# Last output projection: high and low activations in one 512-wide matmul for one strip, and two last slabs issued by token parts

## The chip, the cores and the metric

The kernel runs on one core of a Trainium2 chip. The metric is the device time of one execution in microseconds (us), lower is better. All times of engines below come from one profiled execution.

## What is computed

The reference is one inference step of a two-layer backbone over 384 tokens (128 context tokens and 256 latent tokens) of width 2048. What matters here is its end, the output projection of the odd layer and the normalisation that follows:

```python
D_MODEL = 2048; SEQ = 128; DEC_SEQ = 256; E_C = 4096
def odd_mixer(h, w_in, conv_w, conv_b, ln_g, ln_b, w_out):
    ...
    return (u * jax.nn.silu(g)) @ w_out              # (tokens, 4096) @ (4096, 2048)

    for l in range(DEPTH):
        ...
        y_p = layernorm(ALPHA * y_p + gt_c * o_p, ln_g[l], ln_b[l])   # context tokens
        y_s = layernorm(ALPHA * y_s + gt_s * o_s, ln_g[l], ln_b[l])   # latent tokens
```

## The kernel before

Everything is held transposed: a tile is 128 channels (partitions) by `T` = 384 tokens, `TC` = 128 context tokens in columns 0 to 127 and `TL` = 256 latent tokens behind them. `x` holds the 16 residual tiles (`KD` = 16). The activations of the last projection have 4096 channels, `KE` = 32 tiles.

Matmuls run in the type fp32r, and precision is made up by splitting. Each weight is cut into a high part `w_hi` (made by ScalarE) and a low part `w_lo` (VectorE or GpSimd, L396), each activation into `o_hi` and `o_lo`. A product is the sum of three matmuls, all 384 columns wide and accumulated in one PSUM bank: `w_hi` with `o_hi` (L500), `w_hi` with `o_lo` (L501), `w_lo` with `o_hi` (L502). The function `slab` issues them for one slab of weights, 8 blocks `t` of 128x128, so 24 matmuls, and counts the semaphore `slab_used` up with its last one.

The output projection (`out_projection`, phase `OUT1` for the odd layer) makes the 16 output tiles in four bodies `i`. A body is a quarter: four strips `s` (one output tile each, accumulated in PSUM banks `STRIP[0..3]`) by four parts `q` of the 32 input tiles, 16 slabs, in the order that `OUT_SLABS` gives: part 0 of strips 0 to 3, part 1 of strips 0 to 3, and so on. So slab `k` of a body is strip `k % 4`, part `k // 4`; strip 1 has slabs 1, 5, 9 and 13, and the two last slabs of the kernel are 14 (strip 2) and 15 (strip 3).

When the last slab of a strip is counted, VectorE adds the strip into its residual tile, scaled by the gate `mod`, in two instructions (L1217: latent columns, then context columns, since their gates differ). ScalarE then squares the tile (L856), GpSimd adds tile and square to `total` and `energy` (L1482, L1485). After its last slab TensorE sums `total`, `energy`, the last tile and its square over the partitions with one-column matmuls in full F32 (L646 in `token_columns`), VectorE makes mean and variance, TensorE spreads them (L652), and VectorE, GpSimd and ScalarE normalise the 16 tiles, which SyncE stores. PSUM bank 4 (`B_V`) isn't used by the last projection.

Full F32 matmuls (L604, L605, L606, L620, L622 in the attention, L646 here) show two records per matmul in the trace, fp32r matmuls one. All engines' programs are written out by hand; nothing schedules at run time but the semaphores.

Of the kernel before, what the change touches and what calls it, by code (L numbers as in the profile page):

```python
# [5 lines left out]
ALU = mybir.AluOpType  # L6
# [3 lines left out]
F32R = mybir.dt.float32r  # L10
# [4 lines left out]
KD = D // P  # L15
TC, TL = 128, 256
T = TC + TL
E_MIX = 4096
KE = E_MIX // P
# [13 lines left out]
SLAB_K = 8  # L33
# [141 lines left out]
OUT1 = Phase(ODD, 4, OUT_SLABS)  # L175
# [42 lines left out]
def program(nc, xT, w_ada, w_in_even, w_out_even, w_in_odd, w_out_odd, params, conf_w, rpb,  # L218
            cache_k, cache_v, mask, ident, yT, new_k, new_v):
    ctx = ExitStack()  # L220
    with ctx:
# [3 lines left out]
        def arena(name, nbytes):  # L225

            whole = sb(name, [nbytes // 4])
            return nc.sbuf_base - nbytes, whole

        def placed(name, shape, dt, offset):  # L230
            return nc.alloc_sbuf_tensor_at(name, [P] + shape, dt, offset=offset)


        x = sb("x", [KD, T])


        at, _ = arena("input_or_high", KE * T * 4)
        h_hi = placed("h_hi", [KD, T], F32R, at)
        h_lo = placed("h_lo", [KD, T], F32R, at + KD * T * 4)
        o_hi = placed("o_hi", [KE, T], F32R, at)  # L240

        at, _ = arena("mixed", KE * T * 4)
        o = placed("o", [KE, T], F32, at)
        o_lo = placed("o_lo", [KE, T], F32R, at)
        maps = [placed(f"map{m}", [2, CHUNK], F32, at + m * 8 * CHUNK) for m in range(MAP_RING)]
        raw = [sb(f"raw{s}", [SLAB_K, P]) for s in range(RING)]
        raw_flat = [r[:].rearrange("p t n -> p (t n)") for r in raw]
# [10 lines left out]
        mod = sb("mod", [6, KD, 2])  # L258
# [47 lines left out]
        at = base  # L306
# [24 lines left out]
        def slot_of(ph, k):  # L331
            return FIRST_SLOTS[k] if ph is FIRST and k < FIRST.nw else ph.w(0, k) % RING
# [146 lines left out]
        def _(pe):  # L479
# [4 lines left out]
            def slab(ph, i, k, hi, lo, blocks_ready=None, t0=0, t1=SLAB_K):  # L484

                s, q = ph.weights[k]
                b, value = ph.bank(i, s)
                out = (strip_of(ph, s) if ph is FIRST else STRIP[b])[:, 0:T]
                slot = slot_of(ph, k)
                odd, ready = ph.low(i, k)  # L490
                if t0 == 0:
                    if q == 0 and not (ph is FIRST and s in (CG_, XIN_)):
                        pe.wait_ge(bank_free[b], value)
                    pe.wait_ge(lo_ready[odd], ready)
                for t in range(t0, t1):
                    kk = q * SLAB_K + t
                    last = q == ph.parts - 1 and t == SLAB_K - 1
                    if blocks_ready:
                        pe.wait_ge(blocks_ready[0], blocks_ready[1] + kk + 1)
                    pe.matmul(out, w_hi[slot][:, t, :], hi[:, kk, :], start=(kk == 0), stop=False)  # L500
                    pe.matmul(out, w_hi[slot][:, t, :], lo[:, kk, :], start=False, stop=False)  # L501
                    mm = pe.matmul(out, w_lo[slot][:, t, :], hi[:, kk, :], start=False, stop=last)  # L502
                if t1 == SLAB_K:
                    mm.then_inc(slab_used, 1)


            def map_slots(j, a, q):

                if q == 0 and (j or a):
                    pe.wait_ge(rows_out, 2 * j + a)  # L510
                first = MAPS.index((j, a, q))
                for n in (first, first + 1):
                    pe.wait_ge(map_landed[n % MAP_RING], 16 * (n // MAP_RING + 1))
                for g in range(4):
                    kk, n = 2 * q + g, first + g // 2
                    mm = pe.matmul(bank[B_S1][32 * g:32 * g + 32, 0:CHUNK], cond[:, kk, :],  # L516
                                   maps[n % MAP_RING][:, g % 2, :], start=(q == 0), stop=(q == PARTS - 2))
                    if g % 2:
                        mm.then_inc(map_used, 1)
# [113 lines left out]
            def out_projection(ph, layer):  # L633
                for i in range(ph.bodies):
                    for k in range(ph.nw):
                        slab(ph, i, k, o_hi, o_lo, (osplit_ready, KE * layer) if i == 0 and k % 4 == 0 else None)
                        if i == 1 and k == 2:
                            pe.wait_ge(z_added, 4 * layer + 1)
                            pivot_sum(x[:, 0, :])
                        if not layer and i == ph.bodies - 1 and k == 11:  # L640
                            turn_late()
                token_moments(2 * layer, x, KD * layer)
# [313 lines left out]
        def _(dve):  # L956
            steps = Steps()

            def step(ins):

                ins.then_inc(dve_step, 1)
                dve.wait_ge(dve_step, steps.passed())
# [208 lines left out]
            def out_projection(ph, layer):  # L1171
                def advance(n):

                    k = n - 3
                    if k >= SLAB_K:
                        split_mixed(layer, k)

                def body(i, first, last):
                    for pair in range(8):
                        if not layer and 1 <= pair < 5:  # L1180
                            late_product(i, pair - 1)
                        if not (last and pair == 7):
                            split_low(ph, i, pair + 1)
                        if first and layer:
                            odd_step(PAIRS_ODD + pair)
                        elif first:
                            for n in STEPS_OF.get(pair, ()):
                                advance(n)
                        if not layer and i == ph.bodies - 1 and pair == 6:
                            sum_late()  # L1190
                        if i == 0 and pair == 5:
                            for t in range(4):
                                if layer:
                                    dve.wait_ge(x_ready, t + 1)
                                dve.tensor_scalar(x[:, t, :], x[:, t, :], ALPHA, None, ALU.mult).then_inc(x_scaled, 1)
                            if not layer:
                                next_modulation()
                        if i == 1 and pair == 2:
                            dve.wait_ge(pivot_ready, 2 * layer + 1)
                            step(dve.tensor_scalar(bank[B_S0][:, 0:T], bank[B_S1][:, 0:T], 1.0 / P, None, ALU.mult))  # L1200
                            for t in range(4):
                                dve.wait_ge(z_added, 4 * layer + t + 1)
                                dve.tensor_tensor(x[:, t, :], x[:, t, :], bank[B_S0][:, 0:T], ALU.subtract)\
                                   .then_inc(z_ready, 1)
                        if i == 1 and pair in (3, 4, 5):
                            for t in range(4 * pair - 8, 4 * pair - 4):
                                if layer:
                                    dve.wait_ge(x_ready, t + 1)
                                dve.scalar_tensor_tensor(x[:, t, :], x[:, t, :], ALPHA, bank[B_S0][:, 0:T],
                                                         ALU.mult, ALU.subtract).then_inc(x_scaled, 1)  # L1210
                        for s in {6: (0, 1), 7: (2, 3)}.get(pair, ()):
                            t = 4 * i + s
                            dve.wait_ge(slab_used, ph.used(i, s))
                            dve.wait_ge(x_scaled, KD * layer + t + 1)
                            for c, (a, b) in reversed(tuple(enumerate(((0, TC), (TC, T))))):
# [410 lines left out]
```

## Time and profile before

| | us |
|---|---|
| median of 3 runs | 2606.24 |
| lowest and highest | 2606.22, 2608.06 |
| span of the profiled execution, first to last instruction | 2604.9 |
| TensorE busy in the span | 2556.4 (98%) |
| TensorE weight loads busy | 2502.8 (96%) |
| VectorE busy | 1758.3 (67%) |
| ScalarE busy | 953.7 (37%) |
| GpSimd busy | 893.2 (34%) |

No time of its own is reported for the profiled execution beside its span; the median of the runs lies 1.34 us above that span. Matmuls are pipelined and overlap in the records, so what one costs is the distance from its start to the next one's start, not its length. Loads of weights (PEld) run beside the matmul before them.

### The profile page before, as it was taken

The numbers are of one execution on the slowest core, as the hardware profiler recorded it, in microseconds if no ns is written. First come the engines' busy times: TensorE is split into PE (matmuls) and PEld (weight loads), VectorE is DVE, ScalarE is ACT, GpSimd is POOL, SyncE is SP. The second block draws the span as 40 slices with busy tenths as digits, with TensorE's granted clock in tenths as the row PEclk, the third lists the DMA queues.
The fourth block names the chain that finished last, engine by engine and source line by source line (L and its number), as shares of the span: only waits on it lengthen the run. The fifth ranks groups of instructions, "written<-read, shape, count | busy, mean of one in ns | idle before, by whom it ended". The sixth has DMA issues, their size and how long they took to land.

```text
span 2604.9 us, 40295 instructions
## 1 busy us (share of the span) xinstructions
PE 2556.4 (98%) x14798; PEld 2502.8 (96%) x14798; DVE 1758.3 (67%) x2783; ACT 953.7 (37%) x1248; POOL 893.2 (34%) x588
## 2 busy tenths in 40 slices
PE   7999999999999999999999999999999999999997
PEld 3699999999999999999999999999999999999997
DVE  2367676667767666767543379999999999484223
ACT  1233333333333333334322264433333333463223
POOL 0020000000000000000244476666666666573444
PEclk9999999999999999999999999999999999999998
DMA  9885555555655555554444433433334443563332
GB/s 389 323 226 177 190 177 179 181 182 185 201 185 183 177 171 191 177 178 159 146 142 141 142 116 128 136 134 132 130 130 134 136 132 130 172 212 127 124 130 89
DMA packets 129645, 436.10 MB, mean 167 GB/s; under 512 B 16240, under 2 KB 26736, under 8 KB 129536
## 3 DMA queue, kind: packets, MB, share of 16 engines
q1 hardware_dynamic: 114912, 409.23, 46.6%
q0 software_dynamic: 5408, 12.81, 2.0%
q10 hardware_dynamic: 9216, 12.59, 1.5%
q8 instruction: 70, 1.15, 0.2%
q14 instruction: 39, 0.32, 0.0%
HBM read 423.03 MB, written 15.18 MB: 168 GB/s over the span
## 4 chain that ended last, share of the span: by engine, by line
PE 91%; DMA 3%; DVE 3%; issue 1%; ACT 1%; POOL 1%; SPq 0%; ACTq 0%; DVEq 0%; POOLq 0%
PE bank L500 29%; PE bank L501 29%; PE bank L502 29%; DMA map<-in_w_ada_dram 2%; DMA raw<-in_w_ada_dram 1%; PE bank L516 1%; PE bank L622 1%; DVE o_lo L1147 1%; DVE w_lo L396 1%; PE bank L604 1%; PE bank L558 1%; DVE x L1295 0%; PE bank L613 0%; ACT w_hi L740 0%; POOL w_lo L396 0%
## 5 line engine op out<-in xcount | busy, mean ns | idle before, releaser
L500 PE MATMUL bank<-h_hi,w_hi 128*128 128x384 f32 x3543 | 1196.0, 338 | 2.2 <-DVE h_lo L990 2.2
L502 PE MATMUL bank<-h_hi,w_lo 128*128 128x384 f32 x3543 | 1185.1, 334 | 0.0
L501 PE MATMUL bank<-h_lo,w_hi 128*128 128x384 f32 x3543 | 1184.7, 334 | 0.0
L740 ACT ACTIVATE w_hi<-raw 128x1024 fp32r<-128x1024 f32 x572 | 593.0, 1057 | 804.0 <-PE bank L502 712.6
L396 POOL TENSOR_TENSOR w_lo<-raw,w_hi 128x1024 fp32r<-128x1024 f32 x247 | 603.7, 2461 | 554.2 <-ACT w_hi L740 552.0
L500 PEld LDWEIGHTS bank<-h_hi,w_hi 128*128 128x128 f32 x3543 | 665.8, 188 | 20.7 <-issue 16.4
L501 PEld LDWEIGHTS bank<-h_lo,w_hi 128*128 128x128 f32 x3543 | 666.1, 188 | 0.7
L502 PEld LDWEIGHTS bank<-h_hi,w_lo 128*128 128x128 f32 x3543 | 665.5, 188 | 0.0
L396 DVE TENSOR_TENSOR w_lo<-raw,w_hi 128x1024 fp32r<-128x1024 f32 x325 | 398.4, 1239 | 367.4 <-ACT w_hi L740 351.9
L1371 DVE SCALAR_TENSOR_TENSOR bank<-up,cw,bank 128x399 f32<-128x399 f32 x896 | 487.0, 626 | 0.0
L500 PE MATMUL bank<-o_hi,w_hi 128*128 128x384 f32 x1024 | 344.0, 336 | 4.3 <-DVE o_lo L1147 4.3
L501 PE MATMUL bank<-o_lo,w_hi 128*128 128x384 f32 x1024 | 342.8, 335 | 0.0
L502 PE MATMUL bank<-o_hi,w_lo 128*128 128x384 f32 x1024 | 342.8, 335 | 0.0
L1051 DVE SCALAR_TENSOR_TENSOR part<-raw,cond,part 128x512 f32<-128x512 f32 x450 | 322.9, 778 | 21.9 <-DMA raw<-in_w_ada_dram 21.8
L500 PEld LDWEIGHTS bank<-o_hi,w_hi 128*128 128x128 f32 x1024 | 192.8, 188 | 5.9 <-DVE o_lo L1147 5.5
L501 PEld LDWEIGHTS bank<-o_lo,w_hi 128*128 128x128 f32 x1024 | 192.6, 188 | 0.3
L502 PEld LDWEIGHTS bank<-o_hi,w_lo 128*128 128x128 f32 x1024 | 192.8, 188 | 0.0
L1458 POOL DMA_DIRECT2D out_new_v_dram<-vk x16 | 9.2, 576 | 461.0 <-ACT vk L787 461.0
L1443 POOL DMA_DIRECT2D kcT<-in_cache_k_dram x16 | 8.6, 540 | 428.8 <-DVE o L1129 404.3
L1368 DVE SCALAR_TENSOR_TENSOR bank<-up,cw,pivot 128x128 f32<-128x128 f32 x64 | 102.5, 1645 | 0.0
L1217 DVE SCALAR_TENSOR_TENSOR x<-bank,mod,x 128x256 f32<-128x256 f32 x64 | 23.8, 413 | 111.1 <-PE bank L502 111.1
L896 ACT ACTIVATE sig<-bank 128x384 f32<-128x384 f32 x32 | 15.7, 492 | 195.5 <-PE bank L502 195.5
(186 smaller groups left out, 1484.4 us busy)
## 6 DMA issues: line engine op xcount, KB each, us to landing
raw<-in_w_in_even_dram SPq DMA_DIRECT2D x256, 512.0 KB, 4.1
raw<-in_w_in_odd_dram SPq DMA_DIRECT2D x192, 512.0 KB, 3.3
raw<-in_w_ada_dram SPq DMA_DIRECT2D x120, 512.0 KB, 4.2
map<-in_w_ada_dram SPq DMA_DIRECT2D x64, 512.0 KB, 12.2
raw<-in_w_out_even_dram SPq DMA_DIRECT2D x64, 512.0 KB, 3.5
raw<-in_w_out_odd_dram SPq DMA_DIRECT2D x64, 512.0 KB, 3.3
gates<-sg ACTq DMA_DIRECT2D x32, 192.0 KB, 2.3
lg<-gates ACTq DMA_DIRECT2D x32, 192.0 KB, 4.1
```

Of the source, the lines that this page charges most:

```text
L396: eng.tensor_tensor(w_lo[mine][:], raw[slot][:], w_hi[mine][:].bitcast(F32), ALU.subtract)\
L500: pe.matmul(out, w_hi[slot][:, t, :], hi[:, kk, :], start=(kk == 0), stop=False)
L501: pe.matmul(out, w_hi[slot][:, t, :], lo[:, kk, :], start=False, stop=False)
L502: mm = pe.matmul(out, w_lo[slot][:, t, :], hi[:, kk, :], start=False, stop=last)
L516: mm = pe.matmul(bank[B_S1][32 * g:32 * g + 32, 0:CHUNK], cond[:, kk, :], maps[n % MAP_RING][:, g % 2, :], start=(q == 0), stop=(q == PART ...
L558: ins = pe.transpose(bank[B_S0 + n // 4][:, n % 4 * P:(n % 4 + 1) * P], part[:, n % 2, n // 2 * P:(n // 2 + 1) * P], eye)
L604: pe.matmul(bank[b][:, 0:TL], q_tile, kT[:, TC:T], start=True, stop=True)
L622: mm = pe.matmul(bank[B_V][:, TC:T], v, probT[:, 2 * j:2 * j + 2, :].rearrange("p a b -> p (a b)"), start=(j == 0), stop=(j == 2))
L740: act.activation(w_hi[mine][:], raw[slot][:], ACT.Copy).then_inc(hi_ready, 1)
L1051: ins = dve.scalar_tensor_tensor(to, w, by, to, ALU.mult, ALU.add)
L1368: ins = dve.scalar_tensor_tensor(a[:, a0 + z:b0 + z], src[:, a0 + z:b0 + z], wt, pivot[:, a0:b0], ALU.mult, ALU.subtract)
L1371: ins = dve.scalar_tensor_tensor(a, src, wt, a, ALU.mult, ALU.add)
```

## The change

Only the last quarter (`i == 3`) of the last projection is touched.

Memory: `o_hi` and `o_lo` lie at the addresses that they had, but are now two halves of one tensor `o_both`, so that one access pattern can run over both.

Strip 1 (slabs 1, 5, 9, 13) is issued by `both_streams`: for each block, `w_hi` meets the latent columns of high and low in one matmul of 2 x 256 = 512 columns (into the two halves of `STRIP[1]`), `w_hi` meets the context columns of both in one of 2 x 128 = 256 (into the two halves of bank `B_V`), and `w_lo` meets the high latent columns (256) and the high context columns (128) in one matmul each. High and low sums now lie side by side, so VectorE adds each half in turn: four instructions for the strip instead of two.

Slabs 14 and 15 are issued by `by_tokens`: the three products of all 8 blocks for one part of the tokens, then for the other part. Slab 14 is cut into 192 and 192 columns, slab 15 into 256 (latent) and 128 (context). `slab_used` is still counted once, at the end.

```diff
         h_lo = placed("h_lo", [KD, T], F32R, at + KD * T * 4)
-        o_hi = placed("o_hi", [KE, T], F32R, at)
+        o_both = placed("o_both", [2, KE, T], F32R, at)
+        o_hi, o_lo = (o_both[:, n] for n in range(2))
...
-        o_lo = placed("o_lo", [KE, T], F32R, at)
+        assert at == whole_at + KE * T * 4
...
+            def by_tokens(k, hi, lo, cuts):
+
+                s, q = OUT1.weights[k]
+                b, value = OUT1.bank(3, s)
+                slot = slot_of(OUT1, k)
+                odd, ready = OUT1.low(3, k)
+                pe.wait_ge(lo_ready[odd], ready)
+                for n, (a0, b0) in enumerate(cuts):
+                    out = STRIP[b][:, a0:b0]
+                    for t in range(SLAB_K):
+                        kk, last = q * SLAB_K + t, n and t == SLAB_K - 1
+                        pe.matmul(out, w_hi[slot][:, t, :], hi[:, kk, a0:b0], start=False, stop=False)
+                        pe.matmul(out, w_hi[slot][:, t, :], lo[:, kk, a0:b0], start=False, stop=False)
+                        mm = pe.matmul(out, w_lo[slot][:, t, :], hi[:, kk, a0:b0], start=False, stop=bool(last))
+                mm.then_inc(slab_used, 1)
+
+            def both_streams(k):
...
+                if q == 0:
+                    pe.wait_ge(bank_free[b], value)
+                pe.wait_ge(lo_ready[odd], ready)
+                for t in range(SLAB_K):
+                    kk = q * SLAB_K + t
+                    first, last = kk == 0, kk == KE - 1
+                    latent, context = o_both[:, :, kk, TC:T], o_both[:, :, kk, 0:TC]
+                    pe.matmul(STRIP[b][:].rearrange("p (a b) -> p a b", a=2), w_hi[slot][:, t, :], latent,
+                              start=first, stop=False)
+                    pe.matmul(bank[B_V][:, 0:2 * TC].rearrange("p (a b) -> p a b", a=2), w_hi[slot][:, t, :], context,
+                              start=first, stop=False)
+                    pe.matmul(STRIP[b][:, 0:TL], w_lo[slot][:, t, :], o_hi[:, kk, TC:T], start=False, stop=last)
+                    mm = pe.matmul(bank[B_V][:, 0:TC], w_lo[slot][:, t, :], o_hi[:, kk, 0:TC], start=False, stop=last)
+                mm.then_inc(slab_used, 1)
...
+                        if layer and i == ph.bodies - 1 and ph.weights[k][0] == 1:
+                            both_streams(k)
+                            continue
+                        if layer and i == ph.bodies - 1 and k == ph.nw - 2:
+                            by_tokens(k, o_hi, o_lo, ((T // 2, T), (0, T // 2)))
+                            continue
+                        if layer and i == ph.bodies - 1 and k == ph.nw - 1:
+                            by_tokens(k, o_hi, o_lo, ((TC, T), (0, TC)))
+                            continue
...
+                            ends = layer and i == ph.bodies - 1
                             dve.wait_ge(slab_used, ph.used(i, s))
                             dve.wait_ge(x_scaled, KD * layer + t + 1)
+                            if ends and s == 1:
+                                for c, src in ((1, STRIP[s][:, TL:2 * TL]), (0, bank[B_V][:, TC:2 * TC])):
...
+                                    ins = dve.scalar_tensor_tensor(x[:, t, a:b], src, g, x[:, t, a:b], ALU.mult, ALU.add)
+                                step(ins)
+                                for c, src in ((1, STRIP[s][:, 0:TL]), (0, bank[B_V][:, 0:TC])):
...
+                                ins.then_inc(z_ready, 1)
```

On TensorE, at the first block of strip 1 in the last quarter, the program had these rows before (output and inputs, then partitions by columns; the names are those of the text):

```order
L500 MATMUL bank<-o_hi,w_hi 128x384
L501 MATMUL bank<-o_lo,w_hi 128x384
L502 MATMUL bank<-o_hi,w_lo 128x384
L500 MATMUL bank<-o_hi,w_hi 128x384
L501 MATMUL bank<-o_lo,w_hi 128x384
L502 MATMUL bank<-o_hi,w_lo 128x384
```

In the changed kernel (its lines 502 to 504 are the old 500 to 502, and both halves carry the name `o_both`) the same place, from the last block of slab 0 on, reads:

```order
L502 MATMUL bank<-o_both,w_hi 128x384
L503 MATMUL bank<-o_both,w_hi 128x384
L504 MATMUL bank<-o_both,w_lo 128x384
L538 MATMUL bank<-o_both,w_hi 128x512
L540 MATMUL bank<-o_both,w_hi 128x256
L542 MATMUL bank<-o_both,w_lo 128x256
L543 MATMUL bank<-o_both,w_lo 128x128
L538 MATMUL bank<-o_both,w_hi 128x512
```

A block of strip 1 goes from three matmuls to four, with the same 1152 columns; this stands 32 times.

On TensorE, where slab 14 ends and slab 15 begins, in the changed kernel:

```order
L520 MATMUL bank<-o_both,w_hi 128x192
L521 MATMUL bank<-o_both,w_hi 128x192
L522 MATMUL bank<-o_both,w_lo 128x192
L520 MATMUL bank<-o_both,w_hi 128x256
L521 MATMUL bank<-o_both,w_hi 128x256
L522 MATMUL bank<-o_both,w_lo 128x256
```

Before, both slabs were 24 rows of 384 columns each. Now slab 14 is 48 rows of 192 columns, slab 15 is 24 rows of 256 and then 24 of 128. TensorE has 80 matmuls more in all: 32 in strip 1 and 24 in each of the two slabs.

On VectorE, at the end of the last quarter, before the moments, the changed kernel has these rows (L1280 is the old L1217; the four rows of L1268 and L1273 are strip 1, and in before two rows of L1217 stood in their place):

```order
L1280 SCALAR_TENSOR_TENSOR x<-bank,mod,x 128x256
L1280 SCALAR_TENSOR_TENSOR x<-bank,mod,x 128x128
L1268 SCALAR_TENSOR_TENSOR x<-bank,mod,x 128x256
L1268 SCALAR_TENSOR_TENSOR x<-bank,mod,x 128x128
L1273 SCALAR_TENSOR_TENSOR x<-bank,mod,x 128x256
L1273 SCALAR_TENSOR_TENSOR x<-bank,mod,x 128x128
L1280 SCALAR_TENSOR_TENSOR x<-bank,mod,x 128x256
L1280 SCALAR_TENSOR_TENSOR x<-bank,mod,x 128x128
```

Two rows are added. The programs of ScalarE, GpSimd and SyncE are what they were.

## Rows read from the trace of the kernel before

**Rows 1.** Page, busy us, share of span, instructions; then TensorE's clock in 40 slices

```profile
PE 2556.4 (98%) x14798; PEld 2502.8 (96%) x14798; DVE 1758.3 (67%) x2783; ACT 953.7 (37%) x1248; POOL 893.2 (34%) x588
...
PEclk9999999999999999999999999999999999999998
```

**Rows 2.** Page, the chain that ended last, by engine, share of the span

```profile
PE 91%; DMA 3%; DVE 3%; issue 1%; ACT 1%; POOL 1%; SPq 0%; ACTq 0%; DVEq 0%; POOLq 0%
```

**Rows 3.** Timeline, last part: start us, length us, engine, line, out<-in, count, [idle, releaser]

```profile
2570.01 1.06 ACT L740 ACTIVATE w_hi<-raw 128x1024 fp32r<-128x1024 f32 x1 [3.10 <-PE bank L502]
2571.14 2.40 POOL L396 TENSOR_TENSOR w_lo<-raw,w_hi 128x1024 fp32r<-128x1024 f32 x1 [5.92 <-ACT w_hi L740]
2574.11 0.74 DVE L1217 SCALAR_TENSOR_TENSOR x<-bank,mod,x 128x256 f32<-128x256 f32 x2 [5.94 <-PE bank L502]
...
2578.27 0.74 DVE L1217 SCALAR_TENSOR_TENSOR x<-bank,mod,x 128x256 f32<-128x256 f32 x2 [3.42 <-PE bank L502]
2579.04 0.52 ACT L856 ACTIVATE square<-x 128x384 f32<-128x384 f32 x1 [3.63 <-DVE x L1217]
2579.09 1.02 POOL L1482 TENSOR_TENSOR total<-total,x 128x384 f32<-128x384 f32 x1 [2.17 <-DVE x L1217]
2580.06 1.01 POOL L1485 TENSOR_TENSOR energy<-energy,square 128x384 f32<-128x384 f32 x1
...
2582.43 0.74 DVE L1217 SCALAR_TENSOR_TENSOR x<-bank,mod,x 128x256 f32<-128x256 f32 x2 [3.42 <-PE bank L502]
```

**Rows 4.** Timeline of TensorE matmuls, from the last 384-wide one to the end

```profile
2586.21 0.34 PE L502 MATMUL bank<-o_hi,w_lo 128*128 128x384 f32 x1
2586.39 0.72 PE L646 MATMUL bank<-ones,total 128*128 128x1 f32 x6
2586.98 0.81 PE L646 MATMUL bank<-ones,energy 128*128 128x1 f32 x6
2587.65 0.81 PE L646 MATMUL bank<-ones,x 128*128 128x1 f32 x6
2588.32 0.81 PE L646 MATMUL bank<-ones,square 128*128 128x1 f32 x6
2588.99 0.52 PE L652 MATMUL bank<-eye,rstd 128*128 128x128 f32 x3
```

**Rows 5.** Timeline of TensorE, steady state: first and last of 58 starts without a gap

```profile
2439.75 0.33 PE L500 MATMUL bank<-o_hi,w_hi 128*128 128x384 f32 x1
...
2449.63 0.33 PE L500 MATMUL bank<-o_hi,w_hi 128*128 128x384 f32 x1
```

**Rows 6.** Timeline of TensorE, attention of head 15: full F32 records, 128 and 256 wide

```profile
1228.28 0.38 PE L620 MATMUL bank<-probT,vk 128*128 128x128 f32 x2
1228.50 1.03 PE L622 MATMUL bank<-probT,vk 128*128 128x256 f32 x4
1229.36 0.59 PE L622 MATMUL bank<-probT,cv 128*128 128x256 f32 x2
```

**Rows 7.** Weight loads by form: count, busy us, mean ns of one, idle before

```profile
L501 PEld LDWEIGHTS bank<-o_lo,w_hi 128*128 128x128 f32 x1024 | 192.6, 188 | 0.3
...
L622 PEld LDWEIGHTS bank<-probT,cv 128*128 128x128 f32 x32 | 6.1, 190 | 0.8
...
L646 PEld LDWEIGHTS bank<-ones,total 128*128 128x128 f32 x12 | 1.6, 190 | 0.0
```

**Rows 8.** Windows: length; busy (count) PE, PEld, DVE, ACT, POOL; clock; DMA share, GB/s

```profile
2578.00:2586.30 8.30, 8.30 (x50) 8.30 (x49) 1.49 (x4) 2.54 (x4) 3.98 (x4) 1.00 0.00 0
2586.30:2590.00 3.70, 3.30 (x30) 3.06 (x29) 1.78 (x7) 0.73 (x2) 0.00 (x0) 0.98 0.01 2
2590.00:2605.00 15.00, 0.81 (x3) 0.41 (x3) 11.99 (x26) 8.60 (x13) 9.72 (x10) 0.50 0.59 210
```

More of the change, by code:

```diff
@@ L237, in program @@
         at, _ = arena("input_or_high", KE * T * 4)
+        whole_at = at
         h_hi = placed("h_hi", [KD, T], F32R, at)
         h_lo = placed("h_lo", [KD, T], F32R, at + KD * T * 4)
-        o_hi = placed("o_hi", [KE, T], F32R, at)
+        o_both = placed("o_both", [2, KE, T], F32R, at)
+        o_hi, o_lo = (o_both[:, n] for n in range(2))
         at, _ = arena("mixed", KE * T * 4)
         o = placed("o", [KE, T], F32, at)
-        o_lo = placed("o_lo", [KE, T], F32R, at)
+        assert at == whole_at + KE * T * 4
         maps = [placed(f"map{m}", [2, CHUNK], F32, at + m * 8 * CHUNK) for m in range(MAP_RING)]
@@ L504, in slab @@
                     mm.then_inc(slab_used, 1)
+            def by_tokens(k, hi, lo, cuts):
[13 more added lines that the diff above has]
+            def both_streams(k):
+                s, q = OUT1.weights[k]
+                b, value = OUT1.bank(3, s)
+                slot = slot_of(OUT1, k)
+                odd, ready = OUT1.low(3, k)
+                if q == 0:
[12 more added lines that the diff above has]
+                mm.then_inc(slab_used, 1)
             def map_slots(j, a, q):
@@ L1212, in body @@
                             t = 4 * i + s
+                            ends = layer and i == ph.bodies - 1
                             dve.wait_ge(slab_used, ph.used(i, s))
                             dve.wait_ge(x_scaled, KD * layer + t + 1)
+                            if ends and s == 1:
+                                for c, src in ((1, STRIP[s][:, TL:2 * TL]), (0, bank[B_V][:, TC:2 * TC])):
+                                    a, b = ((0, TC), (TC, T))[c]
+                                    g = mod[:, 3 * layer + 2, t, c:c + 1]
+                                    ins = dve.scalar_tensor_tensor(x[:, t, a:b], src, g, x[:, t, a:b], ALU.mult, ALU.add)
+                                step(ins)
+                                for c, src in ((1, STRIP[s][:, 0:TL]), (0, bank[B_V][:, 0:TC])):
+                                    a, b = ((0, TC), (TC, T))[c]
+                                    g = mod[:, 3 * layer + 2, t, c:c + 1]
+                                    ins = dve.scalar_tensor_tensor(x[:, t, a:b], src, g, x[:, t, a:b], ALU.mult, ALU.add)
+                                ins.then_inc(z_ready, 1)
+                                dve.wait_ge(z_ready, KD * layer + t + 1)
+                                dve.sem_inc(bank_free[s], 1)
+                                continue
                             for c, (a, b) in reversed(tuple(enumerate(((0, TC), (TC, T))))):
```

## Prediction

> **What bounds the kernel now.** I read the page's first part first: TensorE is busy for 98% of the span, no other engine for more than 67%, and its granted clock is at nine tenths or more in every slice but the last [rows 1]. The chain of work that ended last says the same from the other side: 91% of it lies on TensorE [rows 2]. So I went to the place of the change, the last quarter, in the timeline. VectorE adds a strip 4.16 us after the strip before (2574.11, 2578.27, 2582.43), which is one slab of TensorE, and each time it had been idle for 3.42 us or more and was released by a matmul [rows 3]. Nobody makes TensorE wait there: the last high weights are made at 2570.01 and the last low ones at 2571.14 [rows 3], 15 us before the last slab ends, and the window of the two last slabs shows TensorE and its loads busy for all of its 8.30 us, at full clock (2.4 GHz) [rows 8]. What TensorE's matmuls cost there is added to the end one for one.
>
> **Prices of a matmul.** The quantity that matters is the distance between starts. For the fp32r matmuls of 384 columns it is (2449.63 - 2439.75) / 57 = 173.3 ns [rows 5], so a block of three costs 520 ns and a slab 4.16 us, as the steps of VectorE confirm. At 2.4 GHz, 384 columns take 160 ns, so 13.3 ns are over. No fp32r matmul of another width is in the trace. The nearest narrow ones are full F32. The 24 records of one column at the end take (2588.99 - 2586.39) / 24 = 108 ns each [rows 4]: with one column there is next to nothing to stream, so this is the pace at which blocks of weights can be loaded. The 128-wide records take (1228.50 - 1228.28) / 2 = 110 ns, the 256-wide ones (1229.36 - 1228.50) / 4 = 215 ns [rows 6]. The load of an fp32r matmul lasts as long in the records as that of a full F32 one (188 ns against 190) [rows 7]. I take from this that an fp32r matmul costs the larger of two things: its columns at 2.4 GHz plus 13.3 ns, or 110 ns for the next load of weights, which a narrow matmul no longer hides. That gives 226.7 ns for 512 columns, 120 for 256, 110 for 192 (93.3 without the floor) and 110 for 128 (66.7 without it).
>
> A rule of the Trainium skill bears on this (TensorE: Matmul & The Clock Gate, section "LDWEIGHTS (loading the stationary operand)"): a load takes its 128 columns divided by 1.2 GHz, an estimate of 107 ns, whatever the contraction. The one-column records agree with 108 ns. The same page, section "Back-to-back issue gap", gives other figures for streams of load and matmul, 81 ns at 128 columns and 131 ns at 512. By those the block of strip 1 would get cheaper and the whole change would come out as an estimate of some 1 us faster. The trace speaks against the second figure, since 384 columns already cost 173 ns here.
>
> **The change, part by part.**
> Strip 1, 32 blocks: before 3 x 173.3 = 520 ns. Now 226.7 + 120 + 120 + 110 = 576.7 ns. The columns are the same 1152, nothing is saved by sharing `w_hi`, because a load of weights stands for every matmul in the trace (14798 of each [rows 1]), also where L500 and L501 follow each other with the same block. The difference is 56.7 ns x 32 = +1.82 us.
> Slab 14, 8 blocks: six matmuls of 192 columns, 6 x 110 = 660 ns against 520, so 140 ns x 8 = +1.12 us.
> Slab 15, 8 blocks: 3 x 120 + 3 x 110 = 690 ns against 520, so 170 ns x 8 = +1.36 us.
> Starting a strip's latent columns first brings nothing back: `slab_used` is counted once, behind the last matmul, and VectorE waits for that count as before.
> VectorE's two added instructions cost nothing on the path. They lengthen the addition of strip 1 from 0.74 us to about 1.5 us [rows 3], counting a pair again and a short step between. ScalarE's square (0.52) and GpSimd's two sums (1.02 and 1.01) then end near 2581.9 instead of 2581.1, and they next have work when strip 2 is added, at 2582.43 before and about 1.1 us later now [rows 3]. If that cover were gone, the price would be the added 0.8 us. TensorE reads `total` only behind its last slab [rows 4], so there is more room still.
> The bank `B_V` and the joined tensor `o_both` add no wait: the one wait on `bank_free` at the strip's first slab is the same one, and no other engine uses the bank in this phase. Reading two rows of columns 48 KB apart isn't shown by any row; I take it as free, since it is the same number of columns, and bound it by the rivals below.
> After the last matmul the chain is as before: 24 one-column records, moments, spread, and 15 us of normalising in which TensorE doesn't matter [rows 4, 8]. The last matmul is narrower, so its drain may end up to 0.1 us sooner; I leave this out.
> Sum: 1.82 + 1.12 + 1.36 = +4.30 us. Against the profiled execution's span of 2604.9 us that is 2609.2; its span lies 1.34 us under the median of the runs, so the time is 2606.24 + 4.3 = **2610.5 us**, 0.16% more.
>
> **Bounds of the unknown prices.** Below: if no floor exists, only 80 added matmuls x 13.3 ns = +1.07 us remain, which gives 2607.3. If the 13.3 ns aren't per matmul but grow with the columns (0.451 ns a column), the floor still holds for 104 narrow matmuls (32 + 48 + 24) and the sum is +4.05 us, in effect the same. A floor that adds to the overhead instead of hiding it (123 ns) makes 104 x 13 ns = 1.4 us more, +5.7 us. A true gain would need the 48 changed blocks, 25 us in all, to run 20% faster to show 0.2%; even with all overhead gone (40 ns of each block) they would give 1.9 us, so I all but exclude it.
>
> **Rivals.**
> *Narrow fp32r matmuls run at the full F32 pace.* The trace shows one record per fp32r matmul at 384 columns only. A full F32 matmul has two records, and costs 2 x 110 = 220 ns at 128 columns and 2 x 215 = 430 at 256 [rows 6]; at 192, by the pace of 0.84 ns a column and record, 322. If the single pass is granted only from some width on, and 192 and 128 lie below it, strip 1 costs 226.7 + 120 + 120 + 220 = 686.7 ns, +5.33 us over 32 blocks; slab 14 costs 6 x 322 = 1932 ns a block, +11.3 us; slab 15 costs 360 + 660 = 1020 ns, +4.0 us. Sum +20.6, **2626.9 us**, 0.8% slower. For it: nothing in this trace shows a narrow fp32r matmul at its one-pass price. Against it: the loads look alike and the 108 ns floor suffices to explain why narrow matmuls pay badly. It decides for "slower" as soon as a 192-wide matmul costs over 130 ns (0.9 us of room above my sum, over 48 of them), and this is the rival that ends on the other side of no change.
> *A fixed price per matmul.* 173.3 ns may be not columns plus a little but a rhythm of load and issue that holds for any width up to 384. Then strip 1 costs 226.7 + 3 x 173.3 = 746.7 ns, +7.25 us; the two slabs get 24 x 173.3 ns each, +8.3 us; together +15.6, **2621.8 us**. Against it: the loads of full F32 matmuls, just as long, follow each other every 108 to 110 ns [rows 4, 6, 7].
> *The clock falls.* Narrow matmuls leave the array idle for part of the time. It stands at 1.00 in the two last slabs, 0.98 in the 3.7 us of one-column work behind them, 0.50 after that [rows 8]. One-column records at that clock argue that narrow ones keep it too. If the two slabs ran at the lower level (1.2 GHz), slab 14's 192 columns would take 173 ns each and slab 15's 227 and 120, some 6 us more than my sum, 2616.6.
> *No floor*, as above: 2607.3.
> *The wide matmul is cheap.* If a 512-wide matmul cost no more than a 384-wide one, 173.3 ns, and no floor held, a block of strip 1 would take 173.3 + 120 + 120 + 66.7 = 480 ns, 1.28 us less over 32 blocks, and the two slabs 0.64 us more: 2605.6. Against it: 512 columns at 2.4 GHz are 213 ns, and the 384-wide one shows no column below that pace [rows 5]. It is the direction in which the issue-gap figures of the Trainium skill point.
>
> **How the numbers follow.** A measurement of this kernel can tell about 0.2%, 5.2 us, from no change. Chances: my sum (with its near variants) 0.55, F32 pace 0.22, fixed price 0.08, clock or something else slower 0.05, no floor 0.06, a cheap wide matmul 0.02, a gain over 0.2% 0.02. Of the first case 0.07 lies over 5.2 us, with the 123 ns floor. So within 0.2% is 0.48 + 0.06 + 0.02 = 0.56, slower 0.07 + 0.22 + 0.08 + 0.05 = 0.42, faster 0.02. The first case alone has 2609.5 to 2612.5. Without the F32 pace under 8 in 10 would be held, so the range reaches from just below the no-floor case to just above the F32 case: 2607.0 to 2627.5.
>
> **What would show it.** In the changed profile: starts of the four matmuls of a strip 1 block about 227, 120, 120 and 110 ns apart; slab 14's about 110 and the slab 5.3 us long; slab 15 5.5 us; VectorE's steps at the end 5.3 and 5.5 us apart instead of 4.16; a last quarter 4.3 us longer; nothing else moved. A 192-wide start every 320 ns, or two records for each, would say that the F32 pace is right; every 173 ns the fixed price; 93 ns no floor. The prediction is wrong if narrow fp32r matmuls have a pace that none of this trace's rows carries, or if two-row reads cost extra in the 512-wide one.

## The result, and the profile after

| | us |
|---|---|
| before, median of 10 runs in alternation | 2605.66 (2602.43 to 2608.06) |
| changed kernel, median of 10 runs | 2611.44 (2608.57 to 2614.57) |
| ratio | 1.0025, 95% interval 1.0016 to 1.0034 |
| span of the changed kernel's profiled execution, first to last instruction | 2606.9 |

The change makes the kernel slightly slower. The forecast was +4.3 us; the medians stand 5.8 us apart, and the interval runs from 4.2 to 8.9 us. In a second series (below) they stood 4.1 us apart.

The engine totals of the profile's page say little: TensorE has 80 matmuls more and is busy 0.8 us longer (before in [rows 1]):

```profile
PE 2557.2 (98%) x14878; PEld 2503.6 (96%) x14878; DVE 1759.1 (67%) x2785; ACT 953.9 (37%) x1248; POOL 892.9 (34%) x588
```

The totals hide the change because what lies ahead of it varies by more. So the span is best cut at two marks, the first matmul of slab 1 of the last quarter (the first one that differs) and the first one-column matmul behind slab 15. The two stretches behind the marks are called the stretch and the tail below. These are the windows of the kernel before, cut so (columns as in [rows 8]; slab 1 starts 15 slabs of 4.16 us before 2586.39):

```profile
0.00:2523.99 2523.99, 2489.95 (x14409) 2437.05 (x14409) 1734.63 (x2739) 926.97 (x1212) 854.92 (x558) 1.00 0.51 169
2523.99:2586.39 62.40, 62.40 (x361) 62.40 (x361) 9.90 (x12) 17.43 (x21) 28.52 (x21) 1.00 0.25 83
2586.39:2604.90 18.51, 4.02 (x31) 3.38 (x30) 13.77 (x32) 9.33 (x15) 9.72 (x10) 0.59 0.48 171
```

And those of the changed kernel:

```profile
0.00:2521.00 2521.00, 2485.71 (x14409) 2434.25 (x14409) 1734.76 (x2739) 927.13 (x1212) 854.74 (x558) 0.99 0.51 170
2521.00:2587.84 66.84, 66.84 (x441) 65.45 (x441) 10.49 (x14) 17.44 (x21) 28.47 (x21) 1.00 0.24 78
2587.84:2606.90 19.06, 4.68 (x32) 3.88 (x31) 13.84 (x32) 9.33 (x15) 9.71 (x10) 0.56 0.46 166
```

The difference of the two spans is 2.0 us, made of -3.0 ahead of the change, where both have the same 14408 matmuls (a window also counts one that its edge cuts, hence 14409), +4.44 in the changed stretch, and +0.55 in the tail. Spans are given to a tenth of a us, so every tail here is good to 0.05 us. In the stretch TensorE is busy throughout in both and its clock is 1.00, the level of 2.4 GHz, in both.

Inside the stretch, the timeline of TensorE in the changed kernel (columns as in [rows 4]) shows the blocks of strip 1 and the pieces of the two last slabs:

```profile
2575.20 0.45 PE L538 MATMUL bank<-o_both,w_hi 128*128 128x512 f32 x1
2575.48 0.28 PE L540 MATMUL bank<-o_both,w_hi 128*128 128x256 f32 x1
2575.60 0.28 PE L542 MATMUL bank<-o_both,w_lo 128*128 128x256 f32 x1
2575.72 0.22 PE L543 MATMUL bank<-o_both,w_lo 128*128 128x128 f32 x1
2575.78 0.45 PE L538 MATMUL bank<-o_both,w_hi 128*128 128x512 f32 x1
...
2576.93 0.31 PE L520 MATMUL bank<-o_both,w_hi 128*128 128x192 f32 x1
...
2582.33 0.30 PE L520 MATMUL bank<-o_both,w_hi 128*128 128x256 f32 x1
...
2585.21 0.22 PE L520 MATMUL bank<-o_both,w_hi 128*128 128x128 f32 x1
2585.27 0.28 PE L521 MATMUL bank<-o_both,w_hi 128*128 128x128 f32 x1
...
2587.73 0.28 PE L522 MATMUL bank<-o_both,w_lo 128*128 128x128 f32 x1
2587.84 0.78 PE L694 MATMUL bank<-ones,total 128*128 128x1 f32 x6
```

A block of strip 1 takes 580 ns: 2575.20 to 2575.78 here, and by the slab (4.58 us, and the slab behind it takes 4.22 us instead of 4.16, so 4.64 us in all for 8 blocks). Slab 14 takes 5.40 us (2576.93 to 2582.33), the 256-wide part of slab 15 2.88 us (24 x 120 ns), its 128-wide part 2.63 us. Every fp32r matmul has one record still. One thing differs from what was forecast: the narrow matmul is followed by the next start after 55 to 60 ns, and it is the matmul behind it that takes 50 to 60 ns too long (280 to 285 ns instead of 227 for the 512-wide one). The sum of the pair, 340 to 343 ns, is near the forecast (110 + 226.7), its split isn't.

VectorE's four additions of strip 1, and what follows them:

```profile
2577.14 0.74 DVE L1268 SCALAR_TENSOR_TENSOR x<-bank,mod,x 128x256 f32<-128x256 f32 x2 [3.84 <-PE bank L543]
2577.91 0.74 DVE L1273 SCALAR_TENSOR_TENSOR x<-bank,mod,x 128x256 f32<-128x256 f32 x2
2578.69 0.53 ACT L904 ACTIVATE square<-x 128x384 f32<-128x384 f32 x1 [4.83 <-DVE x L1273]
2578.74 1.01 POOL L1545 TENSOR_TENSOR total<-total,x 128x384 f32<-128x384 f32 x1 [3.38 <-DVE x L1273]
2579.70 1.00 POOL L1548 TENSOR_TENSOR energy<-energy,square 128x384 f32<-128x384 f32 x1
2582.53 0.74 DVE L1280 SCALAR_TENSOR_TENSOR x<-bank,mod,x 128x256 f32<-128x256 f32 x2 [3.87 <-PE bank L522]
```

GpSimd is through at 2580.7, 1.8 us before the next addition begins, and VectorE had idled for 3.87 us before it.

### The profile page after: what moved, and what is told of

The parts are those of the page before. It is cut to its first block, busy times and chain, and to the rows that moved or that the text cites. A ratio compares the mean times of both kernels' runs of the same rounds, so it can differ in the third digit from the quotient of the medians.

```text
span 2606.9 us, 40457 instructions
## 1 busy us (share of the span) xinstructions
PE 2557.2 (98%) x14878; PEld 2503.6 (96%) x14878; DVE 1759.1 (67%) x2785; ACT 953.9 (37%) x1248; POOL 892.9 (34%) x588
## 4 chain that ended last, share of the span: by engine, by line
PE 92%; DMA 4%; DVE 2%; issue 1%; ACT 0%; SPq 0%; POOL 0%; ACTq 0%; DVEq 0%; POOLq 0%
PE bank L502 29%; PE bank L504 29%; PE bank L503 29%; DMA map<-in_w_ada_dram 3%; DMA raw<-in_w_ada_dram 1%; PE bank L661 1%; PE bank L555 1%; DVE w_lo L398 1%; PE bank L643 1%; PE bank L597 1%; DVE o_both L1195 0%; DVE x L1358 0%; PE bank L652 0%; PE bank L538 0%; PE bank L644 0%
## 5 line engine op out<-in xcount | busy, mean ns | idle before, releaser
L502 PE MATMUL bank<-o_both,w_hi 128*128 128x384 f32 x976 | 327.5, 336 | 4.2 <-DVE o_both L1195 4.1
L504 PE MATMUL bank<-o_both,w_lo 128*128 128x384 f32 x976 | 326.1, 334 | 0.0
L503 PE MATMUL bank<-o_both,w_hi 128*128 128x384 f32 x976 | 326.0, 334 | 0.0
L502 PEld LDWEIGHTS bank<-o_both,w_hi 128*128 128x128 f32 x976 | 183.2, 188 | 5.7 <-DVE o_both L1195 5.4
L503 PEld LDWEIGHTS bank<-o_both,w_hi 128*128 128x128 f32 x976 | 183.2, 188 | 0.3
L504 PEld LDWEIGHTS bank<-o_both,w_lo 128*128 128x128 f32 x976 | 183.2, 188 | 0.0
L1280 DVE SCALAR_TENSOR_TENSOR x<-bank,mod,x 128x256 f32<-128x256 f32 (+1 forms) x62 | 23.0, 413 | 109.5 <-PE bank L504 100.9
## 6 DMA issues: line engine op xcount, KB each, us to landing
map<-in_w_ada_dram SPq DMA_DIRECT2D x64, 512.0 KB, 12.9
```

## Experiments

Theory A: the price is all in the starts of TensorE. A fp32r matmul costs its columns at 2.4 GHz and some 13 ns, and a narrow one pays for the load of the next weights, which it can't hide, 110 to 112 ns in all. Rivals: the new tensor or the two-row reads cost something of their own (B); the part ahead is changed too (C); narrow matmuls near the end make the clock fall sooner (D). For each run the stretch between the two marks is given, which doesn't carry the variation of what lies ahead. Four kernels (without the narrow matmul, the other order, the form on strip 3, before once more) ran once only, and nothing is concluded from their whole times.

**The joined tensor alone.** The branches in the loop and the additions of strip 1 are taken out again:

```diff
-                        if layer and i == ph.bodies - 1 and ph.weights[k][0] == 1:
-                            both_streams(k)
-                            continue
...
-                            ends = layer and i == ph.bodies - 1
+                            ends = False
```

(the two branches with `by_tokens` go as well.)

> Only the two halves of the activations are joined in one tensor at the same addresses; every instruction is that of before. Theory A (all of the cost is in TensorE's starts in the last quarter): no difference, from the first start of slab 1 of the last quarter to the first one-column matmul 62.4 us as before, tail from there 18.5 us. Rival B (the measured median rose by 5.8 us and the trace shows only 4.4 in that stretch, so the rest comes with the new tensor): 1 to 1.5 us slower than before.

Measured: stretch from 2522.51 to 2584.91, 62.40 us as before, tail 18.39 us. In both, joining the tensors costs nothing. The whole time, ratio 0.9998 (0.9989 to 1.0007), doesn't exclude B's 1 to 1.5 us by itself, since its interval reaches +1.8 us; what B would need would have to lie in the part ahead, and that is inside the range of the other profiles (last section).

**Strip 1 alone.** The two branches with `by_tokens` are taken out.

```diff
-                        if layer and i == ph.bodies - 1 and k == ph.nw - 2:
-                            by_tokens(k, o_hi, o_lo, ((T // 2, T), (0, T // 2)))
-                            continue
-                        if layer and i == ph.bodies - 1 and k == ph.nw - 1:
-                            by_tokens(k, o_hi, o_lo, ((TC, T), (0, TC)))
-                            continue
```

> Strip 1 with high and low inputs side by side, slabs 14 and 15 as before. Theory A: blocks of 581 ns against 520, +1.9 us in the stretch, 0.07% slower. Rival B: 3 us or more. Rival D (the narrow matmuls right ahead of the end let the clock fall sooner, which catches the last one-column matmuls and adds 0.5 us to the tail): tail of 18.5 us here, since no narrow fp32r matmul stands in the last 8 us.

Measured: stretch from 2525.93 to 2590.25, 64.32 us, so +1.92; tail 18.45. Ratio 1.0004 (0.9995 to 1.0013), which doesn't tell 0.07% from nothing.

**The two slabs alone.** The first branch and the four additions are taken out, the `by_tokens` branches stay.

> Slabs 14 and 15 by token parts, strip 1 as before. Theory A: slab 14 5.40 us, slab 15 5.51 us against 4.16, +2.6 us in the stretch. Rival D: the tail is 19.06 us, as in the changed kernel, and the clock falls about 2.5 us after the last fp32r matmul starts, not 3.6 us, so +3.1 us in all.

Measured: slab 14 from 2575.66 to 2581.00, 5.34 us, slab 15 to 2586.53, 5.53 us; together +2.55. Tail 18.47, and the clock fell 3.9 us after the last fp32r matmul's start. D had forecast 2.5 us and a tail of 19.06, and neither is there. Ratio 1.0007 (0.9998 to 1.0016). The stretches of the two parts add up to the whole: 1.92 + 2.55 = 4.47 against 4.44.

**The changed kernel again**, on the same chip as these three.

> The changed kernel once more. Theory A: the stretch again +4.4 us (66.8 us against 62.4), whatever the time up to there does; median +4.3 to +5.0 us, of which the tail may give 0.5. Rival C (what lies ahead of the last quarter changed too): the time from the span's start to slab 1 of the last quarter is longer here than in the kernel with joined tensors alone, by more than the 3 us by which two profiles of hardly different kernels already differ there.

Measured: median 2609.23 against 2605.14, +4.1 us, ratio 1.0014 (1.0005 to 1.0023). The stretch runs from 2520.74 to 2587.58, 66.84 us, the same number as in the first profile. The part ahead, 2520.74 us, isn't longer than with the joined tensor alone (2522.51), so what C forecast isn't there; an effect under 1 us on the part ahead couldn't be seen in single profiles. Tail 19.02.

**Slab 14's cut on 36 slabs**, and **slab 15's cut on 36 slabs**, so that the price stands far above the variation. `by_tokens`, which now takes the quarter `i`, is called for parts 1 to 3 of every strip in the last three quarters; `both_streams` and the four additions are taken out:

```diff
-                        if layer and i == ph.bodies - 1 and k == ph.nw - 2:
-                            by_tokens(k, o_hi, o_lo, ((T // 2, T), (0, T // 2)))
-                            continue
+                        if layer and i and k >= 4:
+                            by_tokens(k, o_hi, o_lo, ((T // 2, T), (0, T // 2)), i)
+                            continue
```

The second has `((TC, T), (0, TC))` for the cut.

> The cut of slab 14 (192 and 192 columns) on 36 slabs: parts 1 to 3 of every strip in the last three quarters; strip 1 otherwise as before. Theory A (a narrow fp32r matmul pays a floor of 110 to 112 ns, wherever it stands): 5.34 to 5.40 us a slab, +42 to +45 us, 1.6 to 1.7% slower. Rival E (the two last slabs ran in a quiet end of the kernel; with loads, splits and additions around them TensorE also waits for others): over 50 us. No floor (93 ns): +11 us.

> The cut of slab 15 (256 and 128 columns) on the same 36 slabs. Theory A: 24 x 120 + 24 x 111 ns = 5.5 us a slab, +48 us, 1.85% slower, so a little worse than two halves of 192, although it has the 256-wide matmuls that hide their load. If a 128-wide matmul could go at its own 67 ns: +11 us.

Measured: 2646.03 against 2604.96 for the first, ratio 1.0159 (1.0142 to 1.0176), and 2656.21 for the second, 1.0193 (1.0176 to 1.0210), whose four runs lie further apart (2652.39 to 2661.68). The trace of the first, the starts of 576 matmuls of 192 columns without a break (12 slabs):

```profile
2480.27 0.25 PE L523 MATMUL bank<-o_both,w_hi 128*128 128x192 f32 x1
2480.36 0.28 PE L524 MATMUL bank<-o_both,w_hi 128*128 128x192 f32 x1
2480.47 0.27 PE L525 MATMUL bank<-o_both,w_lo 128*128 128x192 f32 x1
2480.58 0.27 PE L523 MATMUL bank<-o_both,w_hi 128*128 128x192 f32 x1
```

They end at 2544.56, so 64.29 / 576 = 111.6 ns for a 192-wide one, 5.36 us a slab, and 36 x 1.20 = +43 us, inside the interval of the ratio (37 to 46 us). The first alone stands 90 ns before the next; from the second on it is 109 to 117, 111.6 in the mean. In its window TensorE is busy for all of 145 us, with all splits, loads and additions around it, so rival E (TensorE also waits for other engines there) falls:

```profile
2480.00:2625.00 145.00, 145.00 (x1247) 145.00 (x1245) 19.99 (x26) 32.45 (x37) 52.13 (x33) 1.00 0.24 81
```

In the second, slabs follow each other every 5.56 us (2.93 the wide part, 2.63 the narrow one), 36 x 1.40 = +50 us:

```profile
2423.29 0.33 PE L523 MATMUL bank<-o_both,w_hi 128*128 128x256 f32 x1
...
2426.22 0.22 PE L523 MATMUL bank<-o_both,w_hi 128*128 128x128 f32 x1
...
2428.85 0.33 PE L523 MATMUL bank<-o_both,w_hi 128*128 128x256 f32 x1
```

The wide part costs 0.05 us more than in the changed kernel, where 192-wide matmuls stand before it: here its first matmul also takes the surplus of a 128-wide one. The traces give both prices without the variation of the part ahead, from the first cut slab (slab 4 of the second quarter) to the first one-column matmul: 183.04 us in the kernel before (2403.35 to 2586.39), 226.24 us in the first (2399.30 to 2625.54), 233.36 us in the second (2406.67 to 2640.03), so +43.20 and +50.32 us.

**Strip 1 without its narrow matmul** (slabs 14 and 15 as before); the product of low weights and high context columns of one output tile is left out:

```diff
-                    pe.matmul(STRIP[b][:, 0:TL], w_lo[slot][:, t, :], o_hi[:, kk, TC:T], start=False, stop=last)
-                    mm = pe.matmul(bank[B_V][:, 0:TC], w_lo[slot][:, t, :], o_hi[:, kk, 0:TC], start=False, stop=last)
+                    mm = pe.matmul(STRIP[b][:, 0:TL], w_lo[slot][:, t, :], o_hi[:, kk, TC:T], start=False, stop=last)
```

> Strip 1 as in the changed kernel, but without the matmul of low weights with high context columns, the 128-wide one; the context tokens of one output tile lack that product. Slabs 14 and 15 as before. Theory A: the 128-wide matmul costs 110 ns though the records show the next start 55 ns behind it, so the block falls from 581 to 467 ns, below the 520 of before (in which nothing is left out). Rival F (it costs the 55 ns that the records show, and the 512-wide one costs 285): the block falls to 525 ns only.

A block in TensorE's timeline:

```profile
2569.62 0.40 PE L538 MATMUL bank<-o_both,w_hi 128*128 128x512 f32 x1
2569.85 0.28 PE L540 MATMUL bank<-o_both,w_hi 128*128 128x256 f32 x1
2569.97 0.28 PE L542 MATMUL bank<-o_both,w_lo 128*128 128x256 f32 x1
2570.09 0.39 PE L538 MATMUL bank<-o_both,w_hi 128*128 128x512 f32 x1
```

467 ns a block over the slab (3.73 us for 8), stretch 60.69 us. The 128-wide matmul costs 580 - 467 = 113 ns, twice the 53 ns of its columns, and rival F, which takes the records' split at its word, falls: without the narrow one the 512-wide one is back at 467 - 240 = 227 ns.

**The four matmuls in another order**, 256 context, 512, 128, 256 (slabs 14 and 15 as before):

> Strip 1 with the same four matmuls in another order, 256, 512, 128, 256, slabs 14 and 15 as before. Theory A: no order hides the load behind the 128-wide one, since it is the next matmul's load that sticks out; block 577 to 581 ns. Rival G (loads can run further ahead, so a wide matmul right before the narrow one covers for it): block near 533 ns, no slower than 540.

```profile
2572.22 0.28 PE L538 MATMUL bank<-o_both,w_hi 128*128 128x256 f32 x1
2572.34 0.40 PE L540 MATMUL bank<-o_both,w_hi 128*128 128x512 f32 x1
2572.58 0.22 PE L542 MATMUL bank<-o_both,w_lo 128*128 128x128 f32 x1
2572.64 0.33 PE L543 MATMUL bank<-o_both,w_lo 128*128 128x256 f32 x1
2572.80 0.28 PE L538 MATMUL bank<-o_both,w_hi 128*128 128x256 f32 x1
```

Still 580 ns a block (2572.22 to 2572.80). The stretch is 64.43 us (2520.21 to 2584.64), 0.11 us more than in the first order: each of the four slabs behind strip 1 takes 0.03 us longer than 4.16, which no run explains. Now the 512-wide one stands right before the narrow one and covers nothing for it, and the surplus has moved to the 256-wide matmul behind the narrow one (160 to 170 ns instead of 120). Rival G falls.

What the two orders leave: if the 111 ns were a pace at which matmuls are issued, and the issue could run ahead beside wide matmuls, four of them in a block would need 444 ns, less than the 533 of their columns and 13 ns each, and the block would take those 533. So it is something that only the one matmul beside it can cover, as a load of weights would be. That it is the load itself, and not some other minimum per pair of load and matmul, is argued from the 108 ns of the one-column records; no run has a matmul without a load of its own.

**Strip 1 in three wide matmuls**: the low weights meet all 384 high columns in a third bank, and VectorE adds the strip in six instructions (its lines aren't shown).

```diff
-                    pe.matmul(STRIP[b][:, 0:TL], w_lo[slot][:, t, :], o_hi[:, kk, TC:T], start=False, stop=last)
-                    mm = pe.matmul(bank[B_V][:, 0:TC], w_lo[slot][:, t, :], o_hi[:, kk, 0:TC], start=False, stop=last)
+                    mm = pe.matmul(bank[B_MISC][:, 0:T], w_lo[slot][:, t, :], o_hi[:, kk, :], start=first, stop=last)
```

> Strip 1 in three matmuls a block: 512 (high weights, latent, both streams), 256 (high weights, context, both) and 384 (low weights, all tokens, in a third bank); VectorE adds the strip in six instructions. Slabs 14 and 15 as before. Theory A: same columns, same number of matmuls, none narrow, so 226.7 + 120 + 173.3 = 520 ns a block, the stretch is 62.4 us as before and the time is the same. If sending both streams past a weight had a price or a gain of its own (two rows read at once, one load shared), it would show here alone, as a block other than 520 ns.

```profile
2571.79 0.39 PE L538 MATMUL bank<-o_both,w_hi 128*128 128x512 f32 x1
2572.02 0.28 PE L540 MATMUL bank<-o_both,w_hi 128*128 128x256 f32 x1
2572.14 0.34 PE L542 MATMUL bank<-o_both,w_lo 128*128 128x384 f32 x1
2572.31 0.39 PE L538 MATMUL bank<-o_both,w_hi 128*128 128x512 f32 x1
```

520 ns a block, stretch 2521.87 to 2584.27, 62.40 us, exactly that of before; ratio 1.0002 (0.9992 to 1.0011). Sending both streams past a weight neither gains nor costs; four more instructions of VectorE than before in this place don't show either.

**The four-matmul form on strip 3**, the last one:

```diff
-                        if layer and i == ph.bodies - 1 and ph.weights[k][0] == 1:
+                        if layer and i == ph.bodies - 1 and ph.weights[k][0] == 3:
...
-                            if ends and s == 1:
+                            if ends and s == 3:
```

> Strip 3, the last one to be added, in the form of strip 1 of the changed kernel (four matmuls a block, four additions), strips 0 to 2 and slab 14 as before. Theory A: slab 15 4.65 us, stretch +1.9 us. The two added instructions of VectorE now have no slab of TensorE behind them: the last tile is ready 0.77 us later, 0.3 us of that was slack, so the first matmul that reads the tile x waits about 0.5 us and the tail is 19.0 us (more if the clock falls during it). If these additions are hidden here too: tail 18.4 to 18.5 us.

```profile
2589.09 0.78 PE L688 MATMUL bank<-ones,total 128*128 128x1 f32 x6
...
2590.07 0.74 DVE L1267 SCALAR_TENSOR_TENSOR x<-bank,mod,x 128x256 f32<-128x256 f32 x2
2590.85 0.52 ACT L898 ACTIVATE square<-x 128x384 f32<-128x384 f32 x1 [3.32 <-DVE x L1267]
2590.87 0.83 PE L688 MATMUL bank<-ones,x 128*128 128x1 f32 x6 [0.33 <-DVE x L1267]
```

TensorE now waits for VectorE, 0.33 us by the row, and reaches the tile 1.78 us after the first one-column matmul instead of 1.26 us [rows 4]; the stretch is 64.26 us (2524.83 to 2589.09), the tail 18.91 us. With the cover gone, the two added instructions cost some 0.5 us, as worked out before the run.

**The kernel before, once more**, for the tail and for what varies.

> The kernel before once more, for what varies by itself. Theory A: stretch 62.4 us; the start of slab 1 of the last quarter anywhere between 2520 and 2526 us; tail 18.4 to 18.5 us, or 19.0 when the clock falls within some 3 us of the last fp32r matmul. Rival D (only kernels with narrow matmuls at the end get the 19.0): never 19.0 here.

```profile
2583.33 0.34 PE L502 MATMUL bank<-o_hi,w_lo 128*128 128x384 f32 x1
2583.51 0.72 PE L646 MATMUL bank<-ones,total 128*128 128x1 f32 x6
...
2585.43 0.89 PE L646 MATMUL bank<-ones,square 128*128 128x1 f32 x6
2586.18 1.82 PE L652 MATMUL bank<-eye,rstd 128*128 128x128 f32 x6
```

```profile
2585.00:2586.00 1.00, 1.00 (x12) 1.00 (x12) 0.32 (x2) 0.01 (x1) 0.00 (x0) 1.00 0.00 0
2586.00:2587.50 1.50, 1.46 (x8) 1.06 (x8) 0.73 (x3) 0.20 (x1) 0.00 (x0) 0.51 0.00 0
```

The stretch is 62.40 us again. The tail is 18.79 us here, without a narrow fp32r matmul in the kernel: the granted clock goes from 1.00 to 0.50 (the level of 1.2 GHz) at 2586.0, 2.7 us after the last fp32r matmul starts, and the last one-column matmuls and the spread (L652) run at the lower level. (The moments here and below are those of the clock's own entries in the trace; windows like the two above only bracket them.) In the two profiles of the changed kernel it falls after 2.5 us and catches more of them (19.06 and 19.02). The kernel without the narrow matmul in strip 1 has 2.5 us and 19.02 too. Where it falls after 3.6 to 5.1 us the tail is 18.4 to 18.5 us (before, the joined tensor, strip 1 alone, the two slabs alone, the other order). The three wide matmuls, the form on strip 3 and the 36 cuts at 192 belong there too (4.1 to 4.7 us; 18.33, 18.91 with its wait, 18.46). In the kernel with 36 cuts at 128 the clock fell after 1.7 us and the tail was 19.97. So D falls as stated: an early fall doesn't need narrow matmuls, and they don't bring it in the kernel with the two slabs alone. Whether they make it likelier, and what sets its moment, stays open.

## Why the prediction was right

*Where the time goes.* All that the traces tie to the change is where the prediction put it, in TensorE's starts of the last quarter, at an unchanged clock, with no other engine waited for: +4.44 us against the forecast +4.30.

*Strip 1.* Forecast 576.7 ns a block and +1.82 us, measured 580 and +1.92. *Slab 14.* 5.28 us, measured 5.34 alone and 5.40 behind strip 1, whose last narrow matmul leaves its load to be waited for: +1.24 against +1.12. *Slab 15.* 5.52 us, measured 5.51: +1.35 against +1.36. (The three make 4.51, not 4.44, because the 0.06 us of that last load count in strip 1 alone and in slab 14 behind it.) The only term that was too small is the floor for narrow matmuls: 111 to 113 ns in place of the 110 read off full F32 records [rows 6]. For the 256-wide ones (120 ns) and the 512-wide one (227 ns in the kernel without narrow ones, against 226.7) the price of columns plus 13 ns holds.

*The rule on weight loads* that the prediction set beside its floor, from the Trainium skill (TensorE: Matmul & The Clock Gate, "LDWEIGHTS (loading the stationary operand)"), 107 ns as an estimate, agrees to within 4 to 6 ns with the 111 to 113 ns of a narrow fp32r matmul. The 81 ns at 128 columns and 131 ns at 512 of its section "Back-to-back issue gap" don't hold for these matmuls: 111 to 113 and 227 ns were measured. The "some 1 us faster" that the prediction worked out from them hangs on what one puts in for 192 columns, which the section doesn't give: with 120 ns for 256 columns from the rows it comes out at 0.4 us faster (110 ns for 192) or 1.4 us (89 ns, between its two figures), an estimate, and either way the measured sign is the other one.

*The rivals.* The full F32 pace (a 192-wide start every 322 ns) and the fixed price of 173 ns are refuted by the 111.6 ns over 576 starts; no floor (93 ns) by the same, a cheap wide matmul by 227 ns. A fall of the clock in the two slabs isn't there, 1.00 in all of the stretch.

*Covers.* The two added instructions of VectorE cost nothing behind strip 1 (tail 18.45 us with them), and about 0.5 us behind strip 3, where nothing hides them. The joined tensor and the two-row reads cost nothing in the stretch (62.40 us in both runs that test them), as taken. One reading was off without harm: 2571.14 is when the last low weights begin to be made; they are done 2.40 us later [rows 3], still 12.9 us before the last slab ends.

*The total.* The forecast 2610.5 us lies 0.9 us from the measured 2611.44, though partly by luck: it starts from 2606.24, the median of three runs, and the median of before over the series is 2605.66, so the difference measured is 5.8 us, and 4.1 in the second series. Of this 4.44 are shown. The tail, which the prediction left as it was, is another 0.5 us longer in both profiles of the changed kernel, because the clock falls earlier; whether the change has a part in that is open (last experiment). The rest is within the interval. The prediction gave 0.56 to a change within 0.2%, and that question stays close: the first series' estimate, 0.25%, lies above it, the second's, 0.14%, below, and the size shown by the traces is 0.17%.

## What to carry to other kernels

On a TensorE-bound stretch, count columns, then matmuls, then the narrow ones: as these runs read, an fp32r matmul hides the load of the next weights only as far as its own columns last. At 192 and at 128 columns it costs the same 111 to 113 ns, so what such a cut takes off the width brings nothing back. Repeating the same weights in the next matmul saves nothing where, as in this kernel, a load stands for every matmul all the same, and a wide neighbour doesn't cover for a narrow one. Measure a change of a few us by the distance between two marks in the trace rather than by the whole time, and repeat the cheap change many times over (36 slabs here) where the time itself has to show it.

## What the runs showed that was not expected

- The part ahead of the change varies by itself: over eleven profiles whose programs are the same there, slab 1 of the last quarter starts between 2519.6 and 2525.9 us, more than the effect that was to be measured. About half of it is there after 200 us (TensorE's 1000th matmul starts between 197.8 and 201.1 us), and most when the even layer ends (its first one-column matmuls start between 1499.0 and 1503.5 us). One piece shows a cause: with strip 1 alone the granted clock is at 0.50 for 3.4 us more, from 1529.3 us, which no other profile has, and the thousand matmuls around it take 181.2 us instead of 179.6. What sets the rest wasn't tried.
- The surplus of a narrow matmul is booked on the one behind it, where that is a wide one: 55 to 60 ns to the next start, then 50 to 60 ns too many. Only the sum over a block tells the price.
- The fall of the clock at the end comes between 1.7 and 5.1 us after the last fp32r matmul starts, and is worth up to 0.6 us of the tail where it comes after 2.5 us or more, 1.5 us in the one case of 1.7 us.
